# A two-layer hybrid decoder step on eight cores: steps moved where its stages meet

**Profiler page.** The page is one execution under the profiler, slowest core; times in us unless marked ns, Lnnn a source line. Parts: engine busy times, 40 slices in busy tenths (PEclk is TensorE's granted clock), DMA queues, the critical chain, the costliest instruction groups (busy, mean ns, idle before and its releaser), DMA issues.

```text
span 2726.7 us, 58260 instructions; the slowest of 8 cores (2701.7 to 2726.7 us)
## 1 busy us (share of the span) xinstructions
PE 2480.6 (91%) x20298; PEld 1321.9 (48%) x20298; DVE 1174.7 (43%) x2186; ACT 1196.2 (44%) x2237; POOL 782.7 (29%) x873
## 2 busy tenths in 40 slices
PE   5768999999999999999989977998997899999898
PEld 1534555555555545555555433444443345555443
DVE  1354744554446446554464451223226432332333
ACT  1565454454554544545545532554122235544322
POOL 2123323332233232322422433332104211222133
PEclk8879999999999999999999988999998899999999
DMA  9643245244443452444322548563404130332423
GB/s 228 130 125 82 42 96 80 61 102 43 79 90 43 94 73 58 87 69 79 86 37 79 106 87 155 160 210 132 43 1 48 18 49 1 67 67 39 118 93 132
DMA packets 357340, 231.00 MB, mean 85 GB/s; under 512 B 190598, under 2 KB 329998, under 8 KB 355003
## 3 DMA queue, kind: packets, MB, share of 16 engines
q1 hardware_dynamic: 242628, 184.56, 23.2%
q0 software_dynamic: 114432, 42.71, 16.2%
HBM read 205.70 MB, written 64.46 MB: 99 GB/s over the span
## 4 chain that ended last, share of the span: by engine, by line
PE 73%; DVE 9%; issue 7%; ACT 4%; POOL 2%; DMA 2%; SPq 2%; DVEq 0%; PEld 0%; another core or an unknown queue 0%; ACTq 0%; PEldq 0%; POOLq 0%
PE pair L518 20%; PE pair L756 7%; PE pair L532 6%; PE pair L1794 4%; PE pair L2547 4%; PE pair L2193 4%; PE pair L1924 3%; DVE pair L977 3%; PE pair L629 3%; PE pair L603 3%; PE pair L566 2%; PE pair L2200 2%; PE pair L2186 2%; ACT pT L833 1%; PE pair L587 1%
## 5 line engine op out<-in xcount | busy, mean ns | idle before, releaser
L977 DVE SCALAR_TENSOR_TENSOR pair<-T,pair 128x512 f32<-128x512 bf16 x704 | 453.2, 691 | 391.4 <-PE pair L603 381.7
L833 ACT ACTIVATE pT<-pair 128x1024 bf16<-128x1024 f32 x352 | 360.6, 1025 | 553.9 <-DVE pair L977 546.1
L518 PE MATMUL pair<-hT,w 128*128 128x512 bf16 x2048 | 495.4, 387 | 40.9 <-ACT U L821 16.9
L518 PEld LDWEIGHTS pair<-hT,w 128*128 128x128 bf16 x2048 | 184.8, 99 | 257.6 <-issue 68.0
L532 PE MATMUL pair<-w,hT 128*128 128x256 bf16 x2048 | 255.1, 280 | 15.8 <-ACT hT L779 11.3
L756 PE MATMUL pair<-hT,yt 128*128 128x512 bf16 x1024 | 225.9, 381 | 10.0 <-DMA yt<-Ysc 9.6
L518 PE MATMUL pair<-hT,wg 128*128 128x512 bf16 x1024 | 227.8, 379 | 0.0
L532 PEld LDWEIGHTS pair<-w,hT 128*128 128x128 bf16 x2048 | 196.7, 100 | 55.1 <-issue 21.4
L629 PE MATMUL pair<-pT,V 128*64 128x64 bf16 (+3 forms) x3328 | 144.1, 215 | 31.2 <-ACT pT L833 21.3
L756 PEld LDWEIGHTS pair<-hT,yt 128*128 128x128 bf16 x1024 | 98.7, 97 | 131.0 <-issue 13.9
L518 PEld LDWEIGHTS pair<-hT,wg 128*128 128x128 bf16 x1024 | 97.1, 98 | 121.6 <-issue 10.5
(11 more groups left out here) (296 smaller groups left out, 3714.4 us busy)
## 6 DMA issues: line engine op xcount, KB each, us to landing
V<-VN SPq DMA_DIRECT2D x32, 512.0 KB, 5.5
yt<-Ysc SPq DMA_DIRECT2D x16, 1024.0 KB, 5.0
xbuf<-xp SPq DMA_DIRECT2D x32, 512.0 KB, 4.9
V<-xp SPq DMA_DIRECT2D x24, 512.0 KB, 6.9
w<-w_in_e POOLq DMA_DIRECT2D x48, 256.0 KB, 7.9
awq<-ada_w_o SPq DMA_DIRECT2D x24, 512.0 KB, 5.0
awp<-ada_w_e SPq DMA_DIRECT2D x4, 2048.0 KB, 11.7
VN<-V SPq DMA_DIRECT2D x16, 512.0 KB, 3.0
```

Of the source, the lines that this page charges most:

```text
L518: i = e.matmul(p[:, :], lhsT=W[:, k, c0:c0 + 128], rhs=hT[:, k, t0:t0 + 512], start=k == 0, stop=k == 7)
L833: e.activation(out=l.pT[J % 3].rearrange("p h n -> p (h n)"), in_=pair[J % 2][:, :], func=AF.Exp).then_inc(*l.exp.up(J))
L977: i = e.scalar_tensor_tensor(out=v, in0=t, scalar=float(SLOPES[2 * g + hh] * DIL[kind[1]]), in1=v, op0=ALU.mult, op1=ALU.add)
```

**Starting point.**

- time before, median of 3 (lowest): 2737.78 us (2734.84 us)
- the profiled execution, its own time: 2728.23 us
- span of its slowest core (core 7): 2726.7 us, the others 2701.7 to 2717.6 us
- busy: PE, PEld, DVE, ACT, POOL: 91%, 48%, 43%, 44%, 29% of the span
- chain that ended last: PE 73%, DVE 9%, issue 7%, ACT 4%
- y tile (1 MB), median of 16 transfers from issue to landing: 5.0 us
- granted TensorE clock, mean of core 7: 0.962

**Task.**

```python
def even_layer(x, c, g, aw, ab, w_in, cw, cb, w_out, conv_prev, buf_k, buf_v):
    shift, scale, gate = adaln(c, aw, ab)
    h = rmsnorm(x, g) * (1 + scale) + shift
    z = h @ w_in                                   # 1024 -> 8192 columns
    bg, cg, xv, ga, q, k, v, gb = split_cols(z, [W_A, W_A, W_A, W_A, W_B, W_B, W_B, W_B])
    y_a, conv_new = short_conv(bg, cg, xv, cw, cb, conv_prev)
    y_a = y_a * jax.nn.silu(ga)
    o = dilated_attn(q, k, v, slopes)              # (128,1), (512,4), (2048,16), ALiBi, merged
    y_b = o.reshape(Bn, L, W_B) * jax.nn.silu(gb)
    return x + gate * (jnp.concatenate([y_a, y_b], axis=-1) @ w_out)

def odd_layer(x, c, g, aw, ab, w_in, pw, ps, w_out, pool_prev, ret_prev, pos0):
    shift, scale, gate = adaln(c, aw, ab)
    h = rmsnorm(x, g) * (1 + scale) + shift
    z = h @ w_in                                   # 1024 -> 6144 columns
    u, gc, q, k, v, gd = split_cols(z, [W_C, W_C, H_D * DK_D, H_D * DK_D, W_D, W_D])
    y_c, pool_new = pool_mix(u, pool_prev, pos0, pw, ps)     # trailing means of 2, 4, 8, 16 rows, mixed per group
    y_c = y_c * jax.nn.silu(gc)
    ret_new, o = retention(q, k, v, log_g)         # 4 heads of 256, chunks of 128, state 256 x 256
    o = o * lax.rsqrt(jnp.mean(o * o, axis=-1, keepdims=True) + EPS)
    y_d = o.reshape(Bn, L, W_D) * jax.nn.silu(gd)
    return x + gate * (jnp.concatenate([y_c, y_d], axis=-1) @ w_out)

# x_prompt (4, 4096, 1024) and x_sample (32, 1, 1024) go through even_layer, odd_layer and a last rmsnorm;
# the samples use the cached windows, pooling rows and retention states, which are outputs too
```

**Patch.** In l, the evictions of group g + 1 (`group(g + 1)`) move ahead of group g's gate evictions on ScalarE, and ahead of the samples' steps on VectorE. In o0, the third y tile (`ld_y(2)`) is requested right behind the first x rows; the first pair of tiles is turned after tile 4 and not after tile 3; the samples' projection and norm are spread over tiles 6 to 10 and no longer stand behind tile 31, with their rows kept in the second half of hT, which is first written by pair 8. In c, the samples' pooling steps (`c_tail_*`) stand two groups of matmuls later and their last step moves into the next group but one; the outgoing pooling rows have two buffers. In d and o1, the samples' last four steps of head 3 (`tail(3, seg)`) move from the end of d to between tiles 1 to 4 of o1. Left out here are the inlining of `norm_sample_dve` and `norm_sample_act`, the two `ppo` buffers' allocation and store, and the passing of `tail` from the functions of d to those of o1.

```diff
--- before
+++ after
@@ -878,14 +862,16 @@
         e.activation(out=scT, in_=PT2[:, 24:64].rearrange("p (v k) -> p k v", k=8), func=AF.Silu).then_inc(*ada_sc.up())
         for ti in range(8):
             square(ti)
+        group(0)
         for g in range(4):
-            group(g)
             for c in range(2):
                 if g < 2 or (g == 2 and c == 0):
                     square(4 * g + 8 + 2 * c)
                     square(4 * g + 9 + 2 * c)
                 unit(-1, "K%d" % (2 * g + c))
             unit(-1, "q%d" % g)
+            if g < 3:
+                group(g + 1)
             gate(0, "ga", g)
             gate(0, "gb", g)
             if g == 2:
@@ -1521,9 +1509,9 @@
     o0.x1 = [A.alloc("x1t", [D], F32) for _ in range(4)]
     o0.n.xn = [A.alloc("xn", [D], BF16) for _ in range(4)]
     o0.xin = A.alloc("xin", [D], F32, parts=4)
-    o0.s_x = o0.yt[0][0:4, 0:8, :].rearrange("p a b -> p (a b)").bitcast(F32)
-    o0.n.s_t1 = o0.yt[0][0:4, 8:16, :].rearrange("p a b -> p (a b)").bitcast(F32)
-    o0.n.s_hb = o0.yt[1][0:4, 0:4, :].rearrange("p a b -> p (a b)")
+    o0.s_x = hT[0:4, 5, OWN:SEQ].bitcast(F32)
+    o0.n.s_t1 = hT[0:4, 6, OWN:SEQ].bitcast(F32)
+    o0.n.s_hb = hT[0:4, 7, OWN:OWN + D]
     o0.n.x_in = [sem("o0x_in%d" % i, f.x_in[i]) for i in range(3)]
     o0.n.dve = sem("o0norm_dve", f.hd)
     o0.n.act = sem("o0norm_act", f.ha)
@@ -1570,15 +1558,19 @@
         for ti in range(3, NTI):
             t2, sub = divmod(ti, 2)
             o0_tile(e, ti)
-            if sub and t2:
+            if sub and t2 > 1:
                 turned(t2 - 1)
-        for half in range(2):
-            p = take(e, ("o0", "s", half), o0.dve.at(("s", half)))
-            for k in range(16):
-                i = e.matmul(p[0:NS, :], lhsT=ysT[:, k, :], rhs=o0.wo[k][:, half * 512:(half + 1) * 512], start=k == 0, stop=k == 15)
-            i.then_inc(*o0.pe.up(("s", half)))
+            if ti == 4:
+                turned(0)
+            if ti == 6:
+                for half in range(2):
+                    p = take(e, ("o0", "s", half), o0.dve.at(("s", half)))
+                    for k in range(16):
+                        i = e.matmul(p[0:NS, :], lhsT=ysT[:, k, :], rhs=o0.wo[k][:, half * 512:(half + 1) * 512], start=k == 0, stop=k == 15)
+                    i.then_inc(*o0.pe.up(("s", half)))
+            if ti == 10:
+                norm_sample_pe(e, n)
         turned(NTI // 2 - 1)
-        norm_sample_pe(e, n)
         stage_end(e, o0.pe.at())
 
     def o0_act(e):
@@ -1601,6 +1593,8 @@
             if pr == 0:
                 e.wait_ge(*later_in.at())
             pb = bk(("o0", "tr", pr, 0)).bitcast(BF16)
+            if pr == 8:
+                e.wait_ge(*n.pe.at("s_tr"))
             e.wait_ge(*n.pe.at(("tr", pr, 0)))
             for j in range(4):
                 i = e.activation(out=o0_dst(j, pr), in_=pb[:, j * 256:(j + 1) * 256].rearrange("p (r n i) -> p r n i", r=2, i=8), func=AF.Identity,
@@ -1608,11 +1602,19 @@
             i.then_inc(*n.act.up(("h", pr)))
 
         for ti in range(NTI):
-            if ti % 2 and ti >= 3:
+            if ti % 2 and ti >= 5:
                 evicted(ti // 2 - 1)
+            if ti == 4:
+                evicted(0)
             normed(ti)
+            if ti == 7:
+                e.wait_ge(*n.dve.at("s_sum"))
+                rstd_act(e, n.s_ss, D, n.act, "s")
+            if ti == 10:
+                e.wait_ge(*n.pe.at("s_tr"))
+                pb = bk((n.tag, "s_tr")).bitcast(BF16)
+                e.activation(out=hT[:, :, SEQ:SEQ + NS], in_=view(pb[:, 0:8 * NS], [8, NS]), func=AF.Copy).then_inc(*n.act.up("s_hT"))
         evicted(NTI // 2 - 1)
-        norm_sample_act(e, n)
         stage_end(e, n.act.at())
 
     def o0_dve(e):
@@ -1622,6 +1624,9 @@
             if pr == 0:
                 e.wait_ge(*later_in.at())
             pb = bk(("o0", "tr", pr, 1)).bitcast(BF16)
+            if pr == 8:
+                e.wait_ge(*n.pe.at("s_tr"))
+                e.wait_ge(*o0.s_out.at())
             e.wait_ge(*n.pe.at(("tr", pr, 1)))
             for j in range(4, 8):
                 i = e.tensor_scalar(out=o0_dst(j, pr), in0=pb[:, (j - 4) * 256:(j - 3) * 256].rearrange("p (r n i) -> p r n i", r=2, i=8),
@@ -1639,17 +1644,27 @@
                 hs = slice(half * 512, (half + 1) * 512)
                 e.wait_ge(*o0.pe.at((ti, half)))
                 e.tensor_tensor(out=x1[:, hs], in0=bk(("o0", ti, half))[:, :], in1=o0.gate[:, hs], op=ALU.mult).then_inc(*o0.dve.up((ti, half)))
-            if ti % 2 and ti >= 3:
+            if ti % 2 and ti >= 5:
                 evicted(ti // 2 - 1)
-        e.wait_ge(*o0.par_in.at())
-        for half in range(2):
-            hs = slice(half * 512, (half + 1) * 512)
-            e.wait_ge(*o0.pe.at(("s", half)))
-            e.tensor_tensor(out=o0.s_x[:, hs], in0=bk(("o0", "s", half))[0:NS, :], in1=o0.g4[:, hs], op=ALU.mult).then_inc(*o0.dve.up(("s", half)))
-        e.wait_ge(*o0.dve.at(("s", 1)))
-        e.tensor_tensor(out=o0.s_x, in0=o0.s_x, in1=o0.xin, op=ALU.add).then_inc(*o0.dve.up("sx"))
-        e.wait_ge(*o0.dve.at("sx"))
-        norm_sample_dve(e, n, o0.s_x)
+            if ti == 3:
+                evicted(0)
+            if ti == 7:
+                e.wait_ge(*o0.par_in.at())
+                for half in range(2):
+                    hs = slice(half * 512, (half + 1) * 512)
+                    e.wait_ge(*o0.pe.at(("s", half)))
+                    e.tensor_tensor(out=o0.s_x[:, hs], in0=bk(("o0", "s", half))[0:NS, :], in1=o0.g4[:, hs], op=ALU.mult).then_inc(*o0.dve.up(("s", half)))
+                e.wait_ge(*o0.dve.at(("s", 1)))
+                e.tensor_tensor(out=o0.s_x, in0=o0.s_x, in1=o0.xin, op=ALU.add).then_inc(*o0.dve.up("sx"))
+                e.wait_ge(*o0.dve.at("sx"))
+                e.tensor_tensor(out=n.s_t1, in0=o0.s_x, in1=o0.s_x, op=ALU.mult).then_inc(*n.dve.up("s_sq"))
+                e.wait_ge(*n.dve.at("s_sq"))
+                e.tensor_reduce(out=n.s_ss, in_=n.s_t1, axis=AX.X, op=ALU.add).then_inc(*n.dve.up("s_sum"))
+            if ti == 9:
+                e.wait_ge(*n.act.at(("rstd", "s")))
+                e.scalar_tensor_tensor(out=n.s_t1, in0=o0.s_x, scalar=n.s_ss[:, 0:1], in1=n.msh[:, 1, :], op0=ALU.mult, op1=ALU.mult).then_inc(*n.dve.up("s_n"))
+                e.wait_ge(*n.dve.at("s_n"))
+                e.tensor_tensor(out=n.s_hb, in0=n.s_t1, in1=n.msh[:, 0, :], op=ALU.add).then_inc(*n.dve.up("s_h"))
         evicted(NTI // 2 - 1)
         stage_end(e, n.dve.at(), o0.dve.at())
 
@@ -1666,6 +1681,7 @@
                 e.wait_ge(*o0.pool.at(ti - 3))
             e.dma_start(out=n.xbuf[ti % 3], in_=xrow[ti // 16, ti % 16]).then_inc(*n.x_in[ti % 3].up(ti, 16))
         ld_x(0)
+        ld_y(2)
         ld_x(1)
         e.dma_start(out=shT[:, 1, :], in_=MODS[1, 0, NS].rearrange("(j p) -> p j", p=128), allow_slow_non_contiguous=True).then_inc(*later_in.up(None, 16))
         e.dma_start(out=gsc[:, 1, :], in_=MODS[1, 1, NS].rearrange("(j p) -> p j", p=128), allow_slow_non_contiguous=True).then_inc(*later_in.up(None, 16))
@@ -1678,15 +1694,16 @@
         e.dma_start(out=o0.xin, in_=I["xs"]).then_inc(*o0.par_in.up(None, 16))
         for ti in range(NTI):
             t2, sub = divmod(ti, 2)
-            if sub == 1 and t2 + 2 < SEQ // 256:
+            if sub == 1 and t2 and t2 + 2 < SEQ // 256:
                 ld_y(t2 + 2)
+            if ti == 10:
+                e.wait_ge(*o0.dve.at("sx"))
+                e.dma_start(out=X1S, in_=o0.s_x).then_inc(*o0.s_out.up(None, 16))
             if ti >= NTI // 2:
                 e.wait_ge(*o0.pool.at(ti))
                 e.dma_start(out=X1.rearrange("(i r) d -> r i d", r=16)[ti % 16], in_=o0.x1[ti % 4]).then_inc(*o0.x1_out[ti % 4].up(ti, 16))
             if ti + 3 < NTI:
                 ld_x(ti + 3)
-        e.wait_ge(*o0.dve.at("sx"))
-        e.dma_start(out=X1S, in_=o0.s_x).then_inc(*o0.s_out.up(None, 16))
         stage_end(e, o0.x1_out[0].at(), o0.x1_out[1].at(), o0.x1_out[2].at(), o0.x1_out[3].at(), o0.s_out.at())
 
 
...
@@ -1923,8 +1940,10 @@
                     for k in range(8):
                         i = e.matmul(p[:, :], lhsT=W[:, k, s * 128:(s + 1) * 128], rhs=hT[:, k, OWN + tt * 512:OWN + (tt + 1) * 512], start=k == 0, stop=k == 7)
                     i.then_inc(*c.pe.up((u, s)))
-                    if gp and tt >= 2 and s == 1:
+                    if gp and tt >= 2 and s == (3 if tt == 2 else 1):
                         c_tail_pe(e, gp - 1, tt - 1)
+                    if gp >= 2 and tt == 0 and s == 3:
+                        c_tail_pe(e, gp - 2, 3)
                 if tt == NQ - 1:
                     for hf in range(2):
                         p = take(e, ("c", "ppo", gp, hf), c.dve.at(("ppo", gp, hf)))
@@ -1933,8 +1952,6 @@
                 if tt:
                     mix(u - 1)
             mix(gp * NQ + NQ - 1)
-            if gp:
-                c_tail_pe(e, gp - 1, 3)
             c_tail_pe(e, gp, 0)
 
```

(49 more changed lines are left out.)

**Effect.** The kernel now needs 1.2% less time.

| | before | changed |
|---|---|---|
| time, median of 3 (lowest) | 2737.78 us (2734.84) | 2702.71 us (2702.58) |
| ratio | | 0.9878, 95% interval 0.985 to 0.9907 |
| slowest core's span in the profiled execution | 2726.7 us (core 7) | 2702.1 us (core 2) |
| granted TensorE clock, mean of that core | 0.962 | 0.967 |

The account below looks back on a forecast made before the run. TensorE was taken as the busy engine, losing waits at stage seams. Terms 9 + 12 + 1 + 6 + 7 = 35 us off 2737.8 us, less a few for waits that grow, gave 2706 us, range 2688 to 2732 us.

Parts of the forecast that it names:

- Prologue: Layer 0's start: ScalarE's evictions of the next group, put ahead, run under the gates' matmuls; 9 us of 11.3 us waits.
- Start of the output projection: First output projection: third y tile lands some 12 us earlier, fifth tile's matmuls cover most of the other wait; 12 us.
- strongest way to a slower kernel: Output projection: y tile delays x rows, stalling tile after tile; samples' VectorE steps hold up evictions; about 2750 us, no separate chance.
- End of the output projection: First output projection's end: samples' norm wait of 7.3 us goes, but the last tile's wait appears instead; 1 us.
- Pooling: Pooling stage: two more groups of matmuls cover perhaps 6 of 10.8 us; VectorE takes some back, second buffer adds some; 6 us.
- Retention's end: Retention to last projection: samples' matmuls remain, about 12 us; about 5 us of waits go, better clock adds a little; 7 us.

**Why the time was right and two of its terms were not.**

The forecast was 2706 us, by a sum of 35 us in five terms, and the kernel takes 2702.7 us. Where the time came from: TensorE is busy 91% of the span, and the change takes waits of TensorE away at three places: in the pooling stage, in layer 0's prologue and where retention meets the last projection. Each part alone, on top of the kernel before, measured -0.57% for the prologue's order, +0.07% for the output projection, -0.52% for pooling and -0.32% for the samples' last steps. The ratios multiplied give 0.9866 (0.9943 x 1.0007 x 0.9948 x 0.9968), and the whole change measured 0.9878, interval 0.985 to 0.9907. So the parts add up, and three of them are the cause. In the profiles, layer 0 gives 8.7 us, pooling and retention 14.6 us and the end 8.2 us, less 0.8 us in the two stages between: 30.7 us of the 35 us measured, whose interval is 25 to 41 us.

1. *Prologue, 9 us forecast: right at the end, by a longer way.* TensorE's wait for the next group's evictions, which stood behind the gates' evictions, fell from 11.3 to 2.1 us, and the prologue took 14.5 us less. Layer 0 as a whole took 8.7 us less (1551.5 us in the middle of three profiles with the new order, 1560.2 us in the middle of five with the old); timed, the order alone measured 0.9943 of the kernel before, interval 0.9896 to 0.999, so 3 to 28 us. Part of the lead is lost right behind the prologue: on one core the store of the first head's V started 18.2 us earlier, but took 10.5 us instead of 3.2 us until its load could be issued. A direct comparison of the two first profiles would have said that layer 0 gained nothing; the profile of before was 10 us shorter in layer 0 than the middle of its kind.

2. *Start of the output projection, 12 us forecast: wrong.* The step that failed was that the y tile requested sooner, with a full tile of matmuls ahead of the first transposes, would end most of both waits, the one for the y tile and the one for the first pair's normed rows. Of those two it was so: on one core 9.7 and 9.0 us fell to 2.4 us and nothing. But right behind them TensorE waits 12.35 us for the second pair's normed rows and 5.4 us for the fourth y tile, 20.2 us in all where it had been 18.6 us on the same core (medians of the cores 17.4 and 18.4 us). Those rows wait for the third and fourth x rows (the layer's input, added to each tile), whose transfers are requested behind 13 us of requests for small constants, and the third took 15.2 us to land. The stage took 274.6 us (274.1 before), and with this part alone the kernel took 1.0007 times the time of before. The forecast named this danger, x rows held up behind the y tile, as its strongest way to a slower kernel and did not put it into the term. With the third x rows requested ahead of the constants on top of the whole change, the stage's tiles took 4.8 us less in the profile. That came from the fourth y tile, whose request waits for the third tile's sum (a median wait of 2.6 us for y tiles where it had been 7.2 us); the wait for the normed rows did not fall (11.1 us, 10.5 us before that step), since the fourth x rows still stood behind the constants and then took about 11 us to land. How much of the rest is their place in the order, and how much DMA engines that are full from the barrier on (56.8% and 44.4% of their time in two queues), no run separates.

3. *End of the output projection, 1 us forecast: the mechanism was right.* The wait of 7.3 us for the samples' norm was replaced by one of 5.8 us for the last tile's normed rows, and the 7 us of samples' matmuls moved to mid-stage. From the last tile to the next stage it is 7.2 us less (18.6 to 11.4 us), the stage's tiles, with those matmuls among them, are 7.8 us longer: of the 1 us nothing is seen.

4. *Pooling, 6 us forecast: mis-sized, it is 11 to 17 us.* The stage took 16.8 us less in the middle of the cores, and retention behind it 2.2 us more, as it also did with only the output projection's changes (2.1 us), so that loss is not pooling's alone. With pooling's changes alone the stage took 10.8 us less and the kernel 0.9948 times its time, some 14 us less. The term took the sample rows' wait nearly right (10.8 to 3.6 us, 7.2 us less, against 6 us). What it missed is the second output buffer, put at a word ("adds some"): alone it measured 0.9965, interval 0.9949 to 0.9981, and took 5.9 us off the stretch from the start of pooling to the first retention rows (4 to 7 us, by core). VectorE waited four times 1.5 us for a store before it could copy into the one buffer, and each time passed the delay on to TensorE, under the name of the next thing that VectorE wrote. The clock, which the forecast did not have in this term, adds the rest: the granted clock over the stage was 0.96 instead of 0.91 on core 2, and TensorE was busy 148.7 instead of 154.1 us in it. But not every core gets it. In the changed kernel seven cores took 172 us and one 178 us (granted clock 0.90); with pooling's changes alone three took 172 us and five 178 us. So 11 us are waits that went, and 6 us more came on the cores whose clock rose, and why those cores and not the others stays open.

5. *Retention's end, 7 us forecast: right.* It is 8.2 us in the profiles, and with these steps alone moved the kernel took 0.9968 times its time, some 9 us less. The 17.7 us between the stages fell to 0.4 us and the last projection grew by 8.9 us, the matmuls that remain. The two groups of float32 matmuls take 7.4 us (1.92 + 1.92 + 3.55) instead of 11.9 us (6.13 + 5.73), since the clock is granted in full (1.00) between tiles, where it had been 0.58 and 0.63 after waits; the forecast's "about 12 us remain" was for the low clock and its "a little more" was 4.5 us.

So the sum came out by two errors that nearly cancel, which is luck: 13 us forecast for the output projection that are nothing, and 6 us for pooling that are 11 to 17 us (14.6 us with retention in the changed kernel's profile). The rival, a slower kernel of 2750 us by x rows that come late tile after tile, did not come true: the delay is made once, and behind tile 6 the tiles follow each other without waits until the last pair.

**What to carry to other kernels.**

When a wait at the start of a stage ends by requesting one transfer sooner, list the next two or three transfers by their time of need and by what stands ahead of their requests: here the wait moved to them, and moving the third x rows forward helped the fourth y tile and not the pair that still needed the fourth x rows. A wait counted for an engine off the critical path, here VectorE's 1.5 us for a store, can stand in full on the critical engine under another tile's name, so look ahead of the releaser for what the releaser waited for. Small matmuls at a seam can cost double, by their waits and by the clock that goes with them (17.5 us at retention's end, 8.9 us between the last projection's tiles); but where they fill a wait that stays, as at the end of the output projection, moving them gains nothing. Read a stage on every core: the pooling stage's two outcomes, 172 and 178 us, would have been missed on one. And a stage that the change does not touch shows how far two single profiles differ: take it as the scale before reading a gain or loss of that size.

**What the runs showed of the hardware that was not expected.**

One and the same code of layer 0, with the old order, took 1550.1 to 1567.2 us (median of the cores) in five executions, 1.1%, while the pooling stage with the same code repeated to 0.1 us (188.7 and 188.7 us with only the prologue changed, 188.6 us with only the last steps moved; medians of the cores). With the changed pooling code the stage is no longer so steady: its cores took 172 or 178 us with the same program (one of them 174 us), at a granted clock of 0.95 to 0.96 or of 0.90 to 0.91. Layer 0 loads its windows and weights throughout and pooling loads little (DMA share 0.23 in it on core 2, 0.40 in layer 0); whether the loads cause the spread was not tested.
